# Summing the index scores of the running streams over heads from two rounded parts

### What does this kernel compute?

```python
iscore = jnp.einsum('bthd,bsd->btsh', qi, ki_all) * (IDX_DIM ** -0.5)        # 16 index heads of 64
iscore = jnp.einsum('btsh,bth->bts', jax.nn.relu(iscore), wi) * (N_IDX_HEADS ** -0.5)
...
_, sel = lax.top_k(iscore, topk)      # 132 keys per query for the streams
```

### What does the change do?

The rows `r_s` are split into `r_hi` (a copy on ScalarE, rounded to float32r) and `r_lo` (the remainder, a subtraction on VectorE), in a new step `RL`; the buffers are those of another stage. `SEL` multiplies `sel`, now in float32r, by both parts. `sel` is built in float32 in a buffer of the first stage and copied once by ScalarE. The load and split of the next stream's keys (`IKS`) moves between `RL` and `SEL`. The wait for the previous stream's `SEL` moves from VectorE's first addition to ScalarE's copy, since `r_s` is now read by `RL` alone. The planner is given estimates for `RL` and a smaller one for `SEL`.

```diff
 def stream_index_steps():
-    return [("QS",)] + [step for b in range(NB) for step in (("IKS", b), ("HS", b, 0), ("HS", b, 1), ("SEL", b))] + [("ISCS",)]
+    out = [("QS",), ("IKS", 0)]
+    for b in range(NB):
+        out += [("HS", b, 0), ("HS", b, 1), ("RL", b)] + ([("IKS", b + 1)] if b + 1 < NB else []) + [("SEL", b)]
+    return out + [("ISCS",)]
...
+        if kind == "RL":
+            return 0.0
         if kind == "SEL":
-            return end(("HS", step[1], 1))
+            return end(("RL", step[1]))
...
+        elif kind == "RL":
+            act = max(act, dve + HOP) + 0.64
+            dve = max(dve, act + HOP) + 0.6
         elif kind == "SEL":
-            pe += 1.1
+            pe += 0.55
...
+        sel_raw = kw[:, 0:112 + P]
...
-        sel = sb("sel", [P, 112 + P])
+        sel = sb("sel", [P, 112 + P], F32R)
...
+        r_hi, r_lo = (x[:].rearrange("p u t -> p (u t)")[:, 0:KEYS_S] for x in (pt_hi, pt_lo))
...
-            link(nc.gpsimd.memset(sel[:], 0.0))
-            own = sel[:, 112:112 + NS]
+            link(nc.gpsimd.memset(sel_raw, 0.0))
+            own = sel_raw[:, 112:112 + NS]
...
                     b = step[1]
-                    pe.wait_ge(sem_const, 2)
-                    pe.wait_ge(sem_hs_r, 2 * (b + 1))
+                    pe.wait_ge(sem_const, 3)
+                    pe.wait_ge(sem_rs_lo, b + 1)
                     for x in range(2):
-                        last = nc.tensor.matmul(ps[:, 6 + x, 0:HALF_S], sel[:, 112 - NS * b:112 - NS * b + P],
-                                                r_s[:, HALF_S * x:HALF_S * (x + 1)], start=(b == 0), stop=(b == NB - 1))
+                        for part in (r_hi, r_lo):
+                            last = nc.tensor.matmul(ps[:, 6 + x, 0:HALF_S], sel[:, 112 - NS * b:112 - NS * b + P],
+                                                    part[:, HALF_S * x:HALF_S * (x + 1)], start=(b == 0 and part is r_hi),
+                                                    stop=(b == NB - 1 and part is r_lo))
                     last.then_inc(sem_sel_pe, 1)
...
+                act.wait_ge(sem_const, 2)
+                copy(sel[:], sel_raw).then_inc(sem_const, 1)
+                act.wait_ge(sem_const, 3)
...
+                elif kind == "RL":
+                    act.wait_ge(sem_hs_r, 2 * (step[1] + 1))
+                    act.wait_ge(sem_sel_pe, step[1])
+                    copy(r_hi, r_s).then_inc(sem_rs_hi, 1)
...
                     if j == 0:
                         dve.wait_ge(sem_hs_pe, n + 1)
-                        dve.wait_ge(sem_sel_pe, b)
...
+                elif kind == "RL":
+                    dve.wait_ge(sem_rs_hi, step[1] + 1)
+                    low(r_lo, r_s, r_hi).then_inc(sem_rs_lo, 1)
```

More of the change, by code:

```diff
@@ L660, in build @@
         (sem_qs_ld, sem_wi_ld, sem_qs_hi, sem_qs_lo, sem_iks_hi, sem_iks_lo, sem_hs_pe, sem_hs_relu, sem_hs_r, sem_sel_pe,
-         sem_iscs) = semaphores("qs_ld wi_ld qs_hi qs_lo iks_hi iks_lo hs_pe hs_relu hs_r sel_pe iscs")
+         sem_rs_hi, sem_rs_lo, sem_iscs) = semaphores("qs_ld wi_ld qs_hi qs_lo iks_hi iks_lo hs_pe hs_relu hs_r sel_pe sum_hi sum_lo iscs")
         (sem_kk_ld, sem_kk_hi, sem_kk_lo, sem_vv_ld, sem_vv_hi, sem_vv_lo, sem_qq_hi, sem_qq_lo, sem_s_pe, sem_s_max,
```

### What does the profiler show before the change?

The page is one execution under the profiler, slowest core; times in us unless marked ns, Lnnn a source line. Parts: engine busy times, 40 slices in busy tenths (PEclk is TensorE's granted clock), DMA queues, the critical chain, the costliest instruction groups (busy, mean ns, idle before and its releaser), DMA issues.

```text
span 2149.7 us, 29666 instructions
## 1 busy us (share of the span) xinstructions
PE 2100.0 (98%) x11317; PEld 1840.2 (86%) x11317; DVE 1562.3 (73%) x2343; ACT 850.8 (40%) x1223; POOL 459.6 (21%) x201
## 2 busy tenths in 40 slices
PE   5999999999999999999999999999999999999997
PEld 5899999999999988788887787788887787888886
DVE  8887778888888887889587886899896544152105
ACT  7543333333333454333454344542323444332222
POOL 0000000000000023333333332233343232333331
PEclk9999999999999999999999999999999999999999
DMA  6443332222232446444455453322334423367344
GB/s 253 159 146 113 107 129 85 85 88 93 95 105 85 159 157 144 140 144 138 123 151 180 149 167 90 123 88 99 112 101 147 155 91 113 117 206 273 126 163 158
DMA packets 169548, 287.76 MB, mean 134 GB/s; under 512 B 43584, under 2 KB 97856, under 8 KB 169280
## 3 DMA queue, kind: packets, MB, share of 16 engines
q1 hardware_dynamic: 169408, 285.86, 40.8%
HBM read 244.25 MB, written 41.56 MB: 133 GB/s over the span
## 4 chain that ended last, share of the span: by engine, by line
PE 80%; DVE 14%; issue 2%; ACT 2%; DMA 2%; POOL 0%; SPq 0%; DVEq 0%; ACTq 0%
PE ps L1297 31%; PE ps L1364 22%; PE ps L1398 17%; PE ps L1419 5%; DVE isc L2244 3%; DVE top L2243 3%; PE ps L1468 2%; PE ps L1270 2%; DVE w_lo L1924 1%; DVE act_parts L1924 1%; DVE F L2315 1%; DMA conv<-in_x_prompt 1%; PE ps L1536 1%; ACT w_hi L1572 1%; DVE conv L2119 0%
## 5 line engine op out<-in xcount | busy, mean ns | idle before, releaser
L1249 POOL TENSOR_TENSOR w_lo<-w_raw,w_hi 128x1024 fp32r<-128x1024 f32 x186 | 457.1, 2459 | 1644.5 <-ACT w_hi L1572 1644.5
L1297 PE MATMUL ps<-xop,w_hi 128*128 128x320 f32 x3424 | 758.4, 311 | 27.3 <-DVE w_lo L1924 19.0
L1364 PE MATMUL ps<-act_parts,w_hi 128*128 128x512 f32 x1952 | 618.9, 398 | 2.9 <-POOL w_lo L1249 1.8
L1572 ACT ACTIVATE w_hi<-w_raw 128x1024 fp32r<-128x1024 f32 x346 | 366.1, 1059 | 601.0 <-PE ps L1398 196.2
L1297 PEld LDWEIGHTS ps<-xop,w_hi 128*128 128x128 f32 x3424 | 575.6, 189 | 29.8 <-DVE w_lo L1924 23.5
L1297 PE MATMUL ps<-xop,w_lo 128*128 128x320 f32 x1712 | 530.7, 310 | 0.0
L1364 PEld LDWEIGHTS ps<-act_parts,w_hi 128*128 128x128 f32 x1952 | 362.3, 188 | 85.6 <-POOL w_lo L1249 3.0
L1364 PE MATMUL ps<-act_parts,w_lo 128*128 128x512 f32 x976 | 387.0, 397 | 0.0
L1398 PE MATMUL ps<-w_hi,act_parts 128*128 128x512 f32 x1024 | 337.9, 398 | 2.1 <-ACT nat L1733 1.8
L1297 PEld LDWEIGHTS ps<-xop,w_lo 128*128 128x128 f32 x1712 | 323.6, 189 | 0.0
L1398 PEld LDWEIGHTS ps<-w_hi,act_parts 128*128 128x128 f32 x1024 | 193.5, 189 | 49.4 <-ACT nat L1733 2.2
(11 more groups left out here) (201 smaller groups left out, 1959.3 us busy)
## 6 DMA issues: line engine op xcount, KB each, us to landing
w_raw<-in_w_in SPq DMA_DIRECT2D x244, 512.0 KB, 4.5
w_raw<-in_w_out SPq DMA_DIRECT2D x72, 512.0 KB, 4.9
conv<-in_x_prompt SPq DMA_DIRECT2D x17, 512.0 KB, 6.3
conv<-z_mix SPq DMA_DIRECT2D x28, 256.0 KB, 3.8
qraw<-z_qi SPq DMA_DIRECT2D x24, 256.0 KB, 4.4
x<-in_x_a SPq DMA_DIRECT2D x8, 640.0 KB, 10.3
fin_x<-in_x_prompt SPq DMA_DIRECT2D x10, 512.0 KB, 8.3
out<-o_nat SPq DMA_DIRECT2D x10, 512.0 KB, 2.7
```

The source lines that it names most:

```text
L1249: nc.gpsimd.tensor_tensor(w_lo[:, r], weight_source(h), w_hi[:, r].bitcast(F32), ALU.subtract).then_inc(sem_w_lo, 1)
L1297: last = nc.tensor.matmul(ps[:, bank, 0:HALF_A], wt[:, o % RING, k], xop[:, u, part, k], start=(start and k == 0 and wt is w_hi and part = ...
L1364: last = nc.tensor.matmul(ps[:, bank, 0:T_B], wt[:, r, k % 8], a[:, k], start=(k == 0 and wt is w_hi and a is act_hi), stop=(k == KT - 1 a ...
L1572: return nc.scalar.activation(out, in_, ACT.Copy)
```

### What were the times without the change?

| What | Value |
|---|---|
| time, median of 3 runs | 2144.69 us (2144.6 to 2146.44) |
| profiled execution, its own time | 2151.53 us |
| profiled execution, span of the trace | 2149.7 us |
| TensorE (PE) busy | 2100.0 us, 98% |
| weight loads (PEld) busy | 1840.2 us, 86% |
| VectorE (DVE) busy | 1562.3 us, 73% |
| ScalarE (ACT) busy | 850.8 us, 40% |
| GpSimd (POOL) busy | 459.6 us, 21% |
| mean granted TensorE clock | 0.995 of full speed |

### What happened to the run time?

About level: a run takes 0.36% more time than it did.

The changed kernel takes 2153.94 us (median of 5 runs, 2152.34 to 2157.2) against 2146.44 us for the kernel before (median of 5, 2144.6 to 2149.32): a ratio of 1.0036, with a 95% interval of 1.0025 to 1.0046. It is slower by 0.36%. The profiled execution of it took 2157.2 us, with a span of 2155.1 us.

The account below looks back on a forecast made before the run. TensorE was taken to set the pace where the change acts, between about 882 and 955 us. The sum was 2144.7 - 3.0 + 1.0 = 2142.7 us, range 2139.5 to 2147.5 us, with chance 0.66 for within 0.2%.

Parts of the forecast that it names:

- The direct gain: On TensorE in the streams' stage: four rounded products replace two full float32 ones per head sum, 0.38 us less, eight times, 3.0 us.
- All later side steps shift with it; I count that as zero.: Steps planned after the change move to other slots; counted as zero cost, but said to widen the range.
- What was expected of the split itself: ScalarE copy and VectorE subtraction per stream, ahead of TensorE's wait: mostly hidden, costing about 1 us over eight streams.
- collisions with GpSimd: VectorE's subtraction in each stream meeting GpSimd's; one of this shape took 2.58 us when that happened.
- The rival that the prediction named: VectorE late in all eight streams, TensorE waiting at half the head sums and later steps; near 2150 us; slower: chance 0.15.

### Why was the prediction wrong?

The prediction was 2142.7 us (2139.5 to 2147.5), within 0.2% of the kernel before. Measured were 2153.94 us against 2146.44 us, slower by 0.36%.

- **The direct gain was right.** It was put at 0.38 us for each of eight head sums, 3.0 us in all, by the distances between starts on TensorE. The trace after has 0.49 us for a head sum where there were about 0.88 us. With float32 sums in the changed plan, the stretch from the streams' first score step to the end took 1281.8 us, and with split sums in the same plan 1278.6 us: 3.2 us, by one trace of each.
- **The step that failed: "All later side steps shift with it; I count that as zero."** Each weight tile's work is cut into eight slots, and the planner puts all other steps between them, in a fixed order. It was told of a step that holds VectorE for a copy on ScalarE and a subtraction, about 1.4 us per stream in the trace (0.71 us of standing, 0.71 us of work). It answered by putting top-k rounds out of the streams' stage: 17 in 60 us there, 29 before, 17.4 us less work for them (VectorE busy 41.0 us, 54.0 before). Prompt block 3's mask was planned later, in slot 613 and not 592 (the smaller estimate for the head sum alone would have put it in 604), and behind it the attention steps came 7 to 15 slots later against the projections. **This shift is the main cause of the loss**: the old float32 sums in the new plan, with nothing split, took 2163.12 us against 2151.08 us, 0.68% more, and had the same new waits of TensorE (2.8, 3.3 and 2.0 us).
- **How the shift costs time.** A load that must wait for a mask to be written came to stand directly ahead of the output projection's last loads in the in-order DMA queue. The queue stood for 6.4 us (1.5 us before), TensorE then for 3.4 and 2.0 us, and at 1665 to 1675 us it had 0.72 and 0.66 of its clock. With only that load moved behind the others, the stretch fell by 4.0 us, from 1278.6 to 1274.6 us, and the time to 1.0016 of the kernel before. A second wait of 2.9 us, with a window at 0.66 of the clock, came where keys of the softmax arrived late. The sum over the traces: new waits 2.9 + 3.4 + 2.0 us and slow clock 1.7 + 2.5 us by estimate; gone are some 1.2 us of waits near 1670 us and a slow window of 1.7 us that the kernel before had behind a wait near 1812 us; gone too the 3.0 us of the head sums. That makes 6.6 us; the traces differ by 6.2 us.
- **What was expected of the split itself** was a cost of 1 us, with collisions with GpSimd. In the changed kernel there was neither: all eight subtractions took 0.71 us, and TensorE never waited at a head sum. The rival that the prediction named, VectorE falling behind in each stream, did not take place there, where the planner had made room.
- **It did take place where the room was not made.** With split sums in the old plan, TensorE waited 6.3 us for keys and queries from VectorE, and the time was 1.0021 of before (2153.81 us); with the keys split earlier it waited 4.2 us, and the time was 1.0037 (2153.9 us, beside a kernel before that then took 2147.27 and not 2151.08 us). With VectorE's subtraction left out, the waits fell to 1.7 us, the stretch by 5.6 us to 1270.6 us, and the time to 0.9997; the time also lacks a wait of 5.0 us near 810 us, ahead of the stretch, that the run with the subtraction had. So in the old plan the subtraction takes back what the products give; in the new plan the shift takes it, and more.

Open is why five of the six variants have that wait near 810 us (4.8 to 5.9 us), ahead of every step that was moved, and what more the kernel with split sums, old plan and early keys lost in its timed runs. Whether some other plan keeps the 3 us was not tried.

### What carries over to other kernels?

Work that is moved from a full engine to one that a planner also fills is paid for in the plan: before counting the direct gain, print the plan before and after, and look at what now stands at the seams, above all which load in an in-order queue waits for a store. To price the plan by itself, run the old work in the new plan; here that one kernel named the cause. A gain of 3 us on an engine that is never idle is less than one wait of 3 us with the slow clock behind it.

### What did the runs show of the hardware?

- **The clock after a short wait differs between executions of one kernel.** The kernel before waits 1.8 us between 1810 and 1815 us. In one execution the next window of 5 us ran at 0.66 of the clock; in another of the same kernel the 20 us from 1800 us on were at full clock. Windows of the first of the two:

```profile
1810.00:1815.00 5.00, 3.22 (x14) 2.28 (x13) 4.00 (x9) 2.38 (x7) 0.00 (x0) 1.00 0.33 118
1815.00:1820.00 5.00, 5.00 (x18) 3.95 (x18) 0.00 (x0) 1.39 (x4) 2.37 (x1) 0.66 0.98 315
```

In the changed kernel the wait near 1262 us was followed by a window at 0.66 in one execution and by full clock in another. In a slow stretch weight products of 512 columns start 0.43 us apart, at full clock 0.235 us. Two of the slow ones, in the changed kernel:

```profile
1265.44 0.63 PE L1374 MATMUL ps<-act_parts,w_hi 128*128 128x512 f32 x1
1265.87 0.63 PE L1374 MATMUL ps<-act_parts,w_lo 128*128 128x512 f32 x1
```

That there are two levels, 1.2 and 2.4 GHz, is what the Trainium skill states (TensorE: Matmul & The Clock Gate, Part 1: The HAM clock gate); these distances, 1.8 to 1, nearly agree.
- **A split on VectorE beside one on GpSimd** took 2.18 us at 1260.79 us, where it takes 0.69 us alone. The Trainium skill (SBUF — State Buffer, SBUF: two separate sides) says that the two share a pair of ports that one instruction holds for its whole length. The trace of the kernel before agrees: there a split on GpSimd ended at 896.32 + 2.40 = 898.72 us, and the one on VectorE, begun at 896.72 us, at 899.30 us, 0.58 us later.
- **The same code takes a different time by several us.** The first score step of the streams, behind nearly the same instructions in all kernels, started between 875.3 and 882.8 us; two traces of the same kernel were 1.2 to 1.7 us apart, and the variants that come latest have the wait near 810 us. The kernel before alone had runs from 2144.12 to 2157.33 us, so differences of 0.1% needed the traces.
